# A decoder layer with sparse attention on eight cores: when the first loads are issued, and the places of attention, convolution and projections in the unit order

**Trace summary.** The page is one execution under the profiler, slowest core; times in us unless marked ns, Lnnn a source line. Parts: engine busy times, 40 slices in busy tenths (PEclk is TensorE's granted clock), DMA queues, the critical chain, the costliest instruction groups (busy, mean ns, idle before and its releaser), DMA issues.

```text
span 1136.5 us, 20768 instructions; the slowest of 8 cores (1122.5 to 1136.5 us)
## 1 busy us (share of the span) xinstructions
PE 1060.1 (93%) x6773; PEld 465.0 (41%) x6773; DVE 675.7 (59%) x1195; ACT 515.8 (45%) x715; POOL 340.2 (30%) x798
## 2 busy tenths in 40 slices
PE   3798999999999979998988999999999999999996
PEld 1343444344333434343333444444444444444443
DVE  0456967875887898887968968523322432342233
ACT  1376678896976784675722445500330033003200
POOL 5265646652430352002236955201000100110011
PEclk9898989999998999998999999999999999999999
DMA  9874448777287668956377877922441254125010
GB/s 118 136 93 58 57 57 168 149 149 171 112 156 122 84 76 123 210 122 199 100 224 239 281 268 233 309 96 75 149 151 71 75 175 158 39 74 186 1 56 38
DMA packets 35801, 152.19 MB, mean 134 GB/s; under 512 B 5360, under 2 KB 5616, under 8 KB 29424
## 3 DMA queue, kind: packets, MB, share of 16 engines
q1 hardware_dynamic: 28800, 115.59, 30.2%
q0 software_dynamic: 6896, 35.28, 24.4%
HBM read 152.57 MB, written 54.53 MB: 182 GB/s over the span
## 4 chain that ended last, share of the span: by engine, by line
PE 83%; issue 4%; DMA 4%; DVE 4%; ACT 2%; POOL 1%; SPq 0%; DVEq 0%; ACTq 0%; POOLq 0%
PE psum L852 43%; PE psum L1020 19%; PE psum L958 5%; PE psum L994 5%; PE psum L942 3%; PE psum L905 3%; PE psum L922 2%; DMA sgr<-g_scr 1%; DMA convw<-conv_w_t 1%; ACT ptile L1095 1%; ACT rtmp L1063 1%; DMA w_o<-w_o_b 1%; DMA xT<-x_t 1%; PE psum L1003 1%; PE psum L894 0%
## 5 line engine op out<-in xcount | busy, mean ns | idle before, releaser
L852 PE MATMUL psum<-mT,wup 128*128 128x512 bf16 x1024 | 223.1, 379 | 0.6 <-ACT rt L1146 0.6
L1020 PE MATMUL psum<-w_dn,upT 128*128 128x512 bf16 x1024 | 221.7, 379 | 0.0
L1146 ACT ACTIVATE rt<-psum 128x512 bf16<-128x512 f32 x128 | 76.3, 597 | 298.0 <-PE psum L852 297.9
L1095 ACT ACTIVATE ptile<-psum 128x1024 bf16<-128x1024 f32 (+3 forms) x160 | 135.9, 893 | 59.5 <-PE psum L942 59.3
L1020 PEld LDWEIGHTS psum<-w_dn,upT 128*128 128x128 bf16 x1024 | 100.2, 98 | 120.8
L852 PEld LDWEIGHTS psum<-mT,wup 128*128 128x128 bf16 x1024 | 99.8, 98 | 119.4 <-issue 0.7
L1420 DVE TENSOR_TENSOR upT<-rt 128x512 bf16<-128x512 bf16 x128 | 60.3, 476 | 137.3 <-ACT rt L1146 137.3
L1457 POOL TENSOR_SCALAR mv<-mv 128x1 f32<-128x1 f32 (+1 forms) x36 | 19.1, 530 | 404.0 <-DVE mv L1165 388.5
L1173 DVE SCALAR_TENSOR_TENSOR xr<-xr,psum 128x512 f32<-128x512 f32 x64 | 42.6, 682 | 139.8 <-PE psum L1020 137.3
L1299 DVE TENSOR_SCALAR_CACHE_REDUCE junk<-score,tk 128x512 bf16<-128x512 f32 (+6 forms) x70 | 107.7, 1539 | 25.0 <-POOL tk L1500 16.5
L852 PE MATMUL psum<-xT,w_gs 128*128 128x512 bf16 x512 | 121.7, 384 | 0.3 <-ACT sgs L1121 0.3
(11 more groups left out here) (112 smaller groups left out, 1284.8 us busy)
## 6 DMA issues: line engine op xcount, KB each, us to landing
wup<-w_up_b SPq DMA_DIRECT2D x32, 1024.0 KB, 5.8
g_scr<-sgs SPq DMA_DIRECT2D x32, 512.0 KB, 6.5
sgr<-g_scr SPq DMA_DIRECT2D x32, 512.0 KB, 5.1
w_dn_b<-w_down POOLq DMA_DIRECT2D x16, 512.0 KB, 9.9
w_up_b<-w_up POOLq DMA_DIRECT2D x16, 512.0 KB, 7.7
w_dn<-w_dn_b SPq DMA_DIRECT2D x8, 1024.0 KB, 11.9
xr<-x SPq DMA_DIRECT2D x16, 512.0 KB, 6.1
h_scr<-nn SPq DMA_DIRECT2D x16, 512.0 KB, 5.9
```

What stands on the lines that cost most here:

```text
L852: i = nc.tensor.matmul(p, w(c), x[:, c, :], start=(c == 0), stop=(c == n - 1))
L1020: i = nc.tensor.matmul(b.f32, k.upT[f][:, t * 128:(t + 1) * 128], k.w_dn[f // 4][:, f % 4, half * 512:(half + 1) * 512], start=(f == 0), s ...
L1095: nc.scalar.activation(out=k.ptile[:, a % RING, :, 0:n], in_=ps.both(u + (0,), n), func=AF.Exp, scale=0.125).then_inc(*done.on(("exp", m, ...
L1146: nc.scalar.activation(out=k.rt[n % 3], in_=ps.of(u).f32, func=AF.Relu).then_inc(*done.on(u))
```

**Old kernel.**

| | before |
|---|---|
| median of 3 runs | 1137.6 us (1133.65 to 1268.12) |
| the profiled execution | 1137.53 us, its span 1136.5 us |
| spans of the cores | 1122.5 to 1136.5 us |
| granted clock of the cores | 0.974 to 0.982 |
| TensorE busy | 1060.1 us, 93% |
| VectorE busy | 675.7 us, 59% |
| ScalarE busy | 515.8 us, 45% |
| GpSimd busy | 340.2 us, 30% |
| DMA | 152.19 MB, mean 134 GB/s |

**Task.**

```python
z = x @ w_in                       # conv gates and input, q k v, indexer qi ki wi, merge gates
y_a = b_gate * causal_depthwise_conv(c_gate * u, conv_w)          # width 3
ki = layer_norm(ki, idx_k_norm_g, idx_k_norm_b)
score = sum_h wi[t, h] * relu(qi[t, h] . ki[s])                   # 8 heads of 64, causal
sel = top_k(score, 256)                                           # per query
y_b = softmax(q . k[sel] / 8) @ v[sel]                            # 8 heads, 2 kv heads of 64
m = sigmoid(gate_A) * (y_a @ P_A) + sigmoid(gate_B) * (y_b @ P_B)
h = layer_norm(ALPHA * x + m @ w_o, ln1_g, ln1_b)
x = layer_norm(ALPHA * h + relu(h @ w_up) ** 2 @ w_down, ln2_g, ln2_b)
```

**Patch.** The constants and the indexer's query weights are issued without waiting for the first two pieces of x. The lists of what goes with which pair, the leads and the same-shape preference take other values, so that `Plan` gives another order. In the two layer norms, each half's `bn_stats` follows its half's residual directly, where both residuals came first.

```diff
-WITH_PAIR = {2: (("attention", (0,)),), 4: (("attention", (2,)),), 5: (("attention", (3,)),), 7: (("projections", (2,)), ("projections", (3,)), ("attention", (1,)))}
-AFTER_PAIRS = (("gates", ()), ("convolution", ()))
-LEAD = {"sc": 300, "pv": 80, "ixa": 150, "rl": 150, "ixb": 150, "ga": 300, "gb": 300, "cc": 150, "cu": 150, "cb": 150, "q": -5, "k": -5, "v": -5, "qi": 5, "ki": 80, "kn": 80, "kit": 80, "pp": 20, "lh": 5, "ln": 5, "nb": 5, "hT": 5, "gw": -600, "up": -80}
-SAME_SHAPE = 40
+WITH_PAIR = {2: (("attention", (0,)), ("attention", (2,)), ("attention", (3,))), 5: (("projections", (2,)),), 7: (("projections", (3,)),)}
+AFTER_PAIRS = (("attention", (1,)), ("gates", ()), ("convolution", ()))
+LEAD = {"sc": 300, "pv": 5, "ixa": 150, "rl": 150, "ixb": 150, "ga": 300, "gb": 300, "cc": -5, "cu": -5, "cb": -5, "q": -600, "k": -600, "v": -600, "qi": -5, "ki": 150, "kn": 150, "kit": 150, "wo": -10, "lh": -5, "ln": -5, "nb": -5, "hT": -5, "pre": -5, "gw": 5, "up": -150}
+SAME_SHAPE = 0
@@ dve_program
-    def stats(r, st, mv, name, t):
-        for q in range(2):
-            v.wait_ge(*done.at(("res" + name, t, q)))
-            nc.vector.bn_stats(out=st[:, q * 6:(q + 1) * 6], in_=r[:, q * 512:(q + 1) * 512]).then_inc(*done.on(("st" + name, t)))
+    def stats(st, mv, name, t):
         v.wait_ge(*done.now())
@@ residual, after the scalar_tensor_tensor of each half
             b.free(done, ("res" + name, t, half))
+            v.wait_ge(*done.now())
+            nc.vector.bn_stats(out=k.st[t % 2][:, half * 6:(half + 1) * 6], in_=r[:, half * 512:(half + 1) * 512]).then_inc(*done.on(("st" + name, t)))
@@ pool_program
         elif u == ("load", "w_qi"):
-            for piece in range(2):
-                p.wait_ge(*k.x_in[0][piece].at("in"))
@@ sp_program
         if kind == "const":
-            for piece in range(2):
-                sp.wait_ge(*k.x_in[0][piece].at("in"))
```

More of the change, by code:

```diff
@@ L1398, in dve_program @@
             residual(t, "1", 2.0 * ALPHA, u, k.xr_in[t % 3].at(("in", t)))
-            stats(k.xr[t % 3], k.st[t % 2], k.mv[t % 2], "1", t)
+            stats(k.st[t % 2], k.mv[t % 2], "1", t)
             v.wait_ge(*k.w_in_s["lnp1"].at("in"))
@@ L1424, in dve_program @@
             residual(tt, "2", ALPHA, u, k.hr_in[tt % 3].at(("in", tt)))
-            stats(k.xr[tt % 3], k.st[tt % 2], k.mv[tt % 2], "2", tt)
+            stats(k.st[tt % 2], k.mv[tt % 2], "2", tt)
             v.wait_ge(*k.w_in_s["lnp2"].at("in"))
```

**Effect.** New time over old: 0.9912, so faster.

| | before | after |
|---|---|---|
| median | 1136.59 us (1133.65 to 1268.12, 4 runs) | 1126.04 us (1125.09 to 1126.52, 4 runs) |
| ratio to before | | 0.9912, 95% interval 0.9896 to 0.9929 |
| spans of the cores | 1122.5 to 1136.5 us | 1114.1 to 1124.6 us |
| granted clock of the cores | 0.974 to 0.982 | 0.983 to 0.987 |
| TensorE busy, slowest core | 1060.1 us | 1053.1 us |

A forecast was written before the change was run, and what follows sets the result against it. The prediction took TensorE, busy for 93% of the span, to bound the kernel. It summed 1137.6 - 8 (loads) - 0.7 (bn_stats) - 2 (order) to about 1127 us, in a range of 1108 to 1143 us.

The forecast's parts named there:

- First term: At the start: constants issued at once let the key normalisation chain start earlier, a gain of 8 us.
- the wait for x may grow a little: At the start: indexer weights share DMA engines with x, so its 14.6 us wait stays or grows; 8 us taken, not 9.
- The step on the constants: At the start: constants issued at once, 0.23 MB ahead of the x traffic, land by about 12 us, not 28.7 us.
- Second term: In the middle: the new order meets only small waits; better interleave saves some 5 us, counted as 2 us gain.
- The cost put against it: In the unit order: without the preference for one tile shape TensorE changes form more often, costing about the interleave's 5 us.
- Third term: At the end: statistics of the first half move ahead of the last residual, so one bn_stats of 0.69 us leaves the tail.
- The rival: In the middle: new places cover waits and clock dips go, saving 25 us, to 1112 us; 0.17 for over 2% faster.

**Why the total came out and its terms did not.**

The forecast was 1127 us and the measured time is 1126.04 us, a gain of 10 us for a forecast of 10.7 us. The total came out near, but its parts did not, and they made up for each other: inside the changed kernel the loads were worth some 4 us less than was reckoned, and the order alone was worth 3 us more. That the sum fits to 1 us is luck.

- **The main cause of the gain**: TensorE bounds the kernel, and two long stops of it before 100 us became shorter: the wait for the normalised keys behind late constants (10.7 to 1.3 us), and a stop at 80 to 100 us, by the new order (6.5 to 2.4 us idle on average over the cores, granted clock 0.77 to 0.98). A smaller share comes at 160 to 240 us (3.3 to 1.2 us idle, clock 0.97 to 1.00), which the new order alone shows too. The waits on x ahead of the constants and the indexer's weights, taken out alone, gave 8.3 us (ratio 0.9927, 0.9902 to 0.9951), the new order alone 5.0 us (0.9956, 0.9939 to 0.9973), and both with the new place of bn_stats 10 us (0.9912).
- **First term, 8 us for the earlier loads**: right for the kernel in which it was reckoned, 8.3 us (7.5 us by the mean span of the cores). Inside the changed kernel they are worth 4.1 us (1129.34 us with the waits put back, 1125.26 us without). The step had seen that the wait for x may grow a little; it had not seen a second wait behind it. With the keys some 10 us earlier TensorE reaches the x of block 1 before it is in and waits 5.4 us, and then 40 to 60 us runs at a granted clock of 0.91 on average.
- **The step on the constants, landing "by about 12 us"**: they were in at 17.0 us, as the last one took 11.7 us from its issue at 5.3 us. It cost nothing, since the key projection ended only at about 18 us, and VectorE had what it waited for.
- **Second term, 2 us for the order ("the new order of units meets only small waits")**: this step failed. The order alone gave 5.0 us, 4.2 us by the mean span of the cores. The term was taken from the list of waits, sorted by length, and its named releasers. The stop at 80 to 100 us is a gap of 3.3 us that the profile puts down to "issue" (it names nothing that TensorE waited for), with small waits behind it, and the clock after it: eight projection matmuls took 3.62 us instead of 1.90 us. On the slowest core the granted clock of that stretch was 0.74, and in the PEclk line of the page before the slice from 85 to 114 us has the digit 8, as four others have: the sign was on the page, and was not followed.
- **The cost put against it, TensorE changing tile form more often without the same-shape preference**: it does not exist here. With the new leads and places the planner gives the same five lists with the preference at 40 and at 0, and in TensorE's list the form changes 400 times, where it changed 391 times before.
- **What the order gives back**: with it alone the kernel was 9.2 us ahead at the merge of the branches and 2.7 us at the last matmul, in one trace of each. All of it goes between the merge and the start of the down product (228.4 us before, 234.9 us with the new order); from there to the last matmul both take 386.5 us. Most of it is at 560 to 640 us, where the cores idle 9.8 instead of 7.7 us on average, at a clock of 0.92 instead of 0.96, without a large wait that the kernel before doesn't have as well. Why is not shown.
- **Third term, 0.7 us for bn_stats at the end**: mis-sized. The tail became 0.4 us shorter, since the first of two bn_stats in a row held up the second by 0.6 us and the one that now waits for the residual just before it starts 0.2 us later behind it; with bn_stats put behind both residuals again the time stayed where it was (1124.19 us, ratio 0.9908, beside 1125.26 us, ratio 0.9920).
- **The rival, 1112 us by covered waits**: no. The largest wait of the middle, scores on the exponential, is 8.7 us in both traces.

The granted clock belongs to both causes. After the 10.7 us wait the first eight query matmuls of the kernel before took 3.19 us, and eight of the same kind later 1.83 us. Most of the first eight ran at the lower of the two levels of TensorE's clock, 1.2 and 2.4 GHz. The Trainium skill, "TensorE: Matmul & The Clock Gate", section "What's actually happening", puts it as the default state being the throttled one, released by activity. The traces agree for the long stops: behind the waits of 10.7 and 5.4 us and the gaps of the kernel before, matmuls take longer than at the full rate. Behind stops of some 3 us it went either way: with the new order alone seven projection matmuls took 3.17 us behind a gap of 2.77 us on one core, and 1.69 us, the full rate, behind one of 3.31 us on another. So 7.0 of the 11.9 us between the two profiled spans are busy time: TensorE's busy time times what the granted clock lacked, added up over stretches of 5 us, is 19.5 us before and 12.0 us after.

Left open: the full account of the overlap (8.3 and 5.0 us alone, about 10 us together), of which the traces show the second wait for x, the later start and the lower clock behind it; whether the indexer weights' earlier issue adds anything to the constants'; and the cause of the gap at 80 to 100 us. In six traces and on every core with such a gap, one packet of the instruction queue precedes its end by about 2 to 3.5 us, but why that packet is late, and why the new order makes the gap shorter, was not tested.

**What to carry to other kernels.**

Price a wait at the head of a TensorE-bound kernel by what would end next: here the keys came 10 us earlier and the time fell by 4 to 8 us, in part because the next block of x was not in. Before putting a small number on a reordering, go through the slices of low granted clock and the gaps named "issue", as well as the waits with a releaser: a stop costs its own length and often slow matmuls behind it, as here eight in 3.62 us instead of 1.90 us. And time the parts of a change in the changed kernel too, since two that take away neighbouring stops need not add.

**What was not expected of the hardware.**

- TensorE's stream stopped for 2.2 to 8.0 us at the same instruction on all cores, around one 0.02 MB packet of the instruction queue, while the software queue moved x and weights. TensorE went on about 2 to 3.5 us after that packet, on every core and whatever the length of the stop; a gap inside an accumulation, with nothing to wait for, was 1.83 us long.
- Small loads are slow behind large ones: the last constant, 6 KB, took 13.3 us from issue to landing with the x loads under way, and still 11.7 us when issued at once. They did not queue up behind x, though, which landed later. The Trainium skill, "DMA: Bandwidth & Descriptors", section "Queues, rings and completion order", says that each DMA engine goes round the queue rows packet by packet; the trace agrees, as the constants were in at 28.7 us and 17.0 us, and the x of block 1, in the kernel after, at 39.5 us.
- Instructions of VectorE that follow one another without a wait between them overlap a little: a bn_stats of 0.69 us starts 0.60 us after the start of the residual or the bn_stats before it. With a wait for the residual between them it starts 0.79 us after the residual's start.
